# One layer of a streaming encoder on eight cores: other orders of the five instruction queues

### What does this kernel compute?

```python
h = rms_norm(x, g_in[l])
u = h @ w_in[l]
(q_a, k_a, v_a, q_idx, k_idx, w_idx, z_a,
 c_q, c_kv, k_rope, z_b, q_m, z_m) = jnp.split(u, offsets, axis=-1)
y_a = dsa_attention(q_a, k_a, v_a, q_idx, k_idx, w_idx, g_qa[l], g_ka[l], pos, topk)
y_b = mla_attention(c_q, c_kv, k_rope, w_uq[l], g_cq[l], w_ukv[l], g_ckv[l],
                    g_qb[l], g_kb[l], pos)
y_m = memory_attention(q_m, mem, g_mem[l], w_mk[l], w_mv[l], g_qm[l], g_km[l])
y = jnp.concatenate([
    y_a.reshape(B, S, A_WIDTH) * jax.nn.silu(z_a),
    y_b.reshape(B, S, B_WIDTH) * jax.nn.silu(z_b),
    y_m.reshape(B, S, M_WIDTH) * jax.nn.silu(z_m),
], axis=-1)
x = x + y @ w_out[l]
```

### What was edited?

Only the five lists in `ORDER` differ; every event stands in both, once in its list. What each event does is as before, but since the load list also sets which chunk shares a buffer with which, and the list of TensorE sets which bank a result takes, these follow it. The lists of loads, GpSimd and TensorE, in full (those of ScalarE and VectorE are changed in the same manner; on VectorE, `k_scale.0` and `k_scale.1` come before `topk.3`, and `k_scale.3` after `topk.4`, where before `k_scale.0` came after `topk.3` and the other three after `topk.4`):

```diff
     LOADS: """
-        x.0 weights.0 weights.1 weights.8 weights.9 x.1 own.0 x_own.0 weights.10 weights.2 weights.11 x.2 x.3 x.4
-        keys_own.0 weights.3 keys_own.1 keys_own.2 tab.0 weights.12 weights.4 weights.5 x.5 weights.13 keys_own.3
-        keys_own.4 weights.6 x.6 weights.14 keys_own.5 weights.15 keys_own.6 keys_own.7 weights.7 x.7 weights.16 inadm.0
-        weights.17 weights.18 weights.19 u_split.0 weights.20 weights.21 weights.22 weights.24 weights.32 u_split.1
-        weights.25 mem.0 weights.23 weights.26 weights.27 mask.0 weights.33 weights.28 mem_sum.0 weights.29 weights.30
-        weights.34 weights.31 weights.35 weights.36 weights.37 weights.40 weights.41 weights.38 weights.39 weights.42
+        x.0 weights.0 weights.8 weights.9 x.1 weights.1 weights.10 x_own.0 x.2 own.0 weights.2 weights.3 x.3 keys_own.0
+        weights.4 weights.11 keys_own.1 x.4 x.5 weights.12 keys_own.2 weights.5 weights.6 weights.13 weights.14 tab.0
+        keys_own.3 x.6 weights.15 keys_own.4 keys_own.5 keys_own.6 keys_own.7 x.7 weights.7 weights.16 weights.17
+        u_split.0 weights.18 inadm.0 u_split.1 weights.19 weights.20 weights.21 weights.22 weights.24 weights.25
+        weights.23 mem.0 weights.26 weights.27 mask.0 weights.32 weights.33 mem_sum.0 weights.28 weights.29 weights.34
+        weights.30 weights.35 weights.31 weights.36 weights.37 weights.38 weights.40 weights.41 weights.42 weights.39
         weights.43 weights.44 weights.45 weights.46 weights.47
     """,
     GPSIMD: """
-        add.1 add.2 add.3 add.4 clear.0 add.5 own_sum.0 add.6 add.7 x_sum.0 weights.16 weights.17 c_sum.0 weights.18
-        cq_sum.0 ka_sums.0 weights.19 k_sums.0 weights.20 k_sums.1 k_sums.2 weights.21 k_sums.3 weights.22 weights.32
-        weights.23 b_q_sum.0 weights.33 q_sum.0 weights.34 weights.35 weights.36 weights.37 distances.0 weights.38
-        weights.39 mem_sum.0 distances.1 distances.2 km_sums.0
+        add.1 add.2 add.3 own_sum.0 add.4 clear.0 add.5 add.6 add.7 weights.16 x_sum.0 weights.17 weights.18 c_sum.0
+        ka_sums.0 cq_sum.0 weights.19 k_sums.0 weights.20 k_sums.1 k_sums.2 weights.21 weights.22 k_sums.3 weights.23
+        b_q_sum.0 weights.32 weights.33 q_sum.0 weights.34 weights.35 weights.36 weights.37 weights.38 distances.0
+        mem_sum.0 weights.39 distances.1 distances.2 km_sums.0
     """,
...
     TENSOR: """
-        p.0.0 p.8.1 p.8.2 p.9.2 p.9.1 p.1.0 p.2.0 p.10.1 p.8.0 p.9.0 p.10.0 p.10.2 p.11.1 p.3.0 p.12.1 p.11.2 p.12.2
-        p.13.1 own_sum.0 p.11.0 p.12.0 p.13.0 p.14.0 p.15.0 p.13.2 q_idx_T.0 cq_T.0 p.14.2 p.4.0 p.5.0 x_sum.0 p.6.0
-        p.7.0 p.14.1 p.15.1 p.15.2 c_sum.0 p.16.0 kidx_T.0 p.17.0 p.18.0 cq_sum.0 rel.0 p.16.1 rel.1 rel.2 p.19.0 p.16.2
-        rel.3 p.17.1 p.17.2 p.18.2 score.0 b_kv.0 p.20.0 p.21.0 b_q.0 p.19.2 b_kv.1 p.18.1 b_kv.2 p.19.1 b_kv.3 p.20.2
-        p.22.0 p.23.0 ka_T.0 p.21.2 p.20.1 ka_T.1 ka_T.2 p.21.1 b_T.0 b_T.1 p.22.1 b_T.2 b_T.3 p.22.2 b_T.4 b_T.5 p.23.1
-        p.23.2 p.32.0 b_q_T.0 q_T.0 p.32.1 p.24.0 p.25.0 S.0 p.26.0 S.1 p.27.0 p.28.0 p.29.0 S.2 p.33.1 p.33.0 T.0 S.3
-        p.34.0 T.1 p.35.0 p.30.0 p.31.0 p.34.1 T.2 PV.0 PV.1 PV.2 p.35.1 p.36.1 p.36.0 p.37.1 p.37.0 p.38.0 p.39.0 y.0
-        p.38.1 p.39.1 S.4 S.5 T.3 p.40.0 p.41.0 PV.3 T.4 T.5 km_T.0 PV.4 S.6 PV.5 p.42.0 y.1 T.6 S.7 p.43.0 p.44.0 T.7
-        PV.6 PV.7 p.45.0 y.2 p.46.0 p.47.0
+        p.0.0 p.8.2 p.8.1 p.9.2 p.9.1 p.1.0 p.10.1 p.10.2 p.2.0 p.8.0 p.9.0 p.11.1 p.11.2 p.3.0 p.12.2 p.12.1 p.4.0
+        p.13.1 own_sum.0 p.13.2 p.10.0 p.11.0 p.12.0 p.14.1 p.13.0 p.14.0 p.15.0 p.5.0 q_idx_T.0 p.14.2 cq_T.0 p.6.0
+        x_sum.0 p.7.0 p.15.1 p.15.2 c_sum.0 cq_sum.0 p.16.0 p.17.0 kidx_T.0 p.16.1 p.18.0 p.16.2 rel.0 rel.1 p.19.0
+        rel.2 rel.3 p.17.2 p.18.2 score.0 p.17.1 b_kv.0 p.18.1 p.20.0 b_q.0 b_kv.1 p.19.2 b_kv.2 p.20.2 b_kv.3 p.19.1
+        ka_T.0 p.20.1 p.21.2 ka_T.1 ka_T.2 p.21.0 p.22.0 p.23.0 p.21.1 b_T.0 b_T.1 p.22.1 b_T.2 b_T.3 p.22.2 b_T.4 b_T.5
+        p.23.1 b_q_T.0 p.23.2 p.32.0 q_T.0 p.32.1 p.24.0 p.25.0 p.26.0 S.0 S.1 p.27.0 p.28.0 p.33.0 T.0 p.33.1 S.2 PV.0
+        p.29.0 T.1 p.34.1 p.35.1 T.2 p.34.0 p.35.0 p.30.0 PV.1 p.31.0 PV.2 p.36.1 S.3 p.36.0 p.37.0 p.38.0 p.37.1 p.38.1
+        p.39.0 y.0 p.39.1 S.4 p.40.0 T.3 S.5 p.41.0 PV.3 p.42.0 km_T.0 T.4 T.5 S.6 PV.4 PV.5 S.7 y.1 T.6 p.43.0 T.7 PV.6
+        PV.7 p.44.0 y.2 p.45.0 p.46.0 p.47.0
     """,
```

More of the change, by code:

```diff
@@ L100 @@
+        ka_sums.0 cq_sum.0 weights.19 k_sums.0 weights.20 k_sums.1 k_sums.2 weights.21 weights.22 k_sums.3 weights.23
+        b_q_sum.0 weights.32 weights.33 q_sum.0 weights.34 weights.35 weights.36 weights.37 weights.38 distances.0
+        mem_sum.0 weights.39 distances.1 distances.2 km_sums.0
     """,
     SCALAR: """
-        x.0 weights.0 weights.8 weights.1 weights.9 x.1 x.2 weights.2 weights.10 sq.0 sq.1 x.3 x.4 own_sum.0 weights.11
-        sq.2 weights.3 sq.3 weights.12 sq.4 x.5 weights.4 weights.13 weights.14 x.6 sq.5 weights.15 sq.6 weights.5
@@ L104 @@
[L104 to L108, removed]
@@ L109 @@
-        mem.3 T.1 weights.37 S.2 gates.0 T.2 weights.38 mem_sum.0 weights.39 S.3 yT.0 evac_mem.0 evac_mem.1 km_squares.0
-        km_squares.1 T.3 S.4 S.5 T.4 km_T.0 T.5 S.6 yT.1 T.6 S.7 T.7 yT.2
+        weights.0 x.0 weights.8 x.1 sq.0 weights.9 weights.10 weights.1 own_sum.0 x.2 weights.2 x.3 sq.1 weights.3 sq.2
+        weights.11 sq.3 weights.4 sq.4 x.4 weights.12 weights.13 x.5 weights.5 x.6 weights.14 weights.6 sq.5 weights.15
+        sq.6 evac_q_idx.0 weights.7 sq.7 q_idx_T.0 x.7 weights.16 cq_T.0 sq_cq.0 weights.17 evac_ckv.0 evac_ka.0
@@ new lines @@
+        evac_ka.1 evac_ka.2 evac_ka.3 sq_ka.0 sq_ka.1 sq_ka.2 kidx_T.0 weights.18 sq_ka.3 u_split.0 rel.0 rel.1 rel.2
+        rel.3 weights.19 kn.0 weights.20 vb.0 b_q.0 kn.1 vb.1 weights.21 kn.2 vb.2 kn.3 sq_b_q.0 ka_T.0 weights.22 vb.3
+        ka_T.1 ka_T.2 mem.0 evac_qam.0 sq_qam.0 b_T.0 b_T.1 weights.23 b_T.2 b_T.3 b_T.4 weights.32 evac_va.0 b_T.5
+        evac_va.1 evac_va.2 evac_va.3 mem.1 b_q_T.0 q_T.0 mem.2 weights.33 S.0 weights.34 mem.3 T.0 S.1 weights.35 S.2
+        T.1 weights.36 weights.37 T.2 weights.38 mem_sum.0 gates.0 weights.39 S.3 evac_mem.0 yT.0 evac_mem.1
@@ L111 @@
+        km_squares.0 km_squares.1 T.3 S.4 S.5 km_T.0 T.4 T.5 S.6 yT.1 S.7 T.6 T.7 yT.2
     """,
     VECTOR: """
[L113 to L116, removed]
@@ L117 @@
-        topk.3 k_scale.0 k_sums.3 topk.4 k_scale.1 k_scale.2 k_scale.3 topk.5 b_q_n.0 topk.6 mem.0 topk.7 topk.8 topk.9
-        b_q_squares.0 q_sum.0 topk.10 S.0 mem.1 topk.11 S.1 S.2 topk.12 mem.2 topk.13 topk.14 topk.15 distances.0
-        scale_gates.0 mem.3 S.3 y.0 km_sums.0 S.4 S.5 km_scale.0 scale_gates.1 S.6 y.1 S.7 scale_gates.2 y.2 out.0 out.1
+        weights.0 x.0 weights.8 x.1 weights.9 weights.1 own_scale.0 x.2 weights.10 weights.2 x.3 weights.3 weights.11
+        x.4 weights.4 weights.12 gains.0 weights.13 x.5 weights.5 x.6 own_sum.0 weights.14 weights.15 weights.6
@@ new lines @@
+        weights.7 q_idx_T.0 x.7 x_sum.0 cq_T.0 inadm.0 c_sum.0 kidx_twice.0 cq_sum.0 kr_rotate.0 kidx_T.0 ka_sums.0
+        evac_ckv.0 rel.0 rel.1 rel.2 rel.3 u_split.0 score.0 topk.0 k_sums.0 topk.1 topk.2 k_sums.1 ka_scale.0 k_sums.2
+        k_scale.0 k_scale.1 k_sums.3 b_q_squares.0 topk.3 k_scale.2 topk.4 k_scale.3 b_q_n.0 mem.0 topk.5 q_sum.0 topk.6
+        topk.7 topk.8 mem.1 topk.9 topk.10 S.0 mem.2 S.1 topk.11 S.2 topk.12 mem.3 topk.13 topk.14 topk.15 distances.0
+        scale_gates.0 S.3 y.0 km_sums.0 S.4 S.5 km_scale.0 scale_gates.1 S.6 y.1 S.7 scale_gates.2 y.2 out.0 out.1
```

### What does the profiler show before the change?

The page is one execution under the profiler, slowest core; times in us unless marked ns, Lnnn a source line. Parts: engine busy times, 40 slices in busy tenths (PEclk is TensorE's granted clock), DMA queues, the critical chain, the costliest instruction groups (busy, mean ns, idle before and its releaser), DMA issues.

```text
span 136.5 us, 2134 instructions; the slowest of 8 cores (134.6 to 136.8 us)
## 1 busy us (share of the span) xinstructions
PE 121.2 (89%) x687; PEld 81.8 (60%) x687; DVE 85.0 (62%) x173; ACT 76.4 (56%) x156; POOL 57.6 (42%) x70
## 2 busy tenths in 40 slices
PE   5967999996999999999999699997999959999850
PEld 2455637871688767957979599431747726563310
DVE  1243472528662459969888999983999990833320
ACT  4260895253753977144857569940889927655100
POOL 0000057509508147919799900391590693500000
PEclk9999999999999999999999999999999999999999
DMA  4899999999999730687360607799298892080003
GB/s 122 175 255 299 291 303 322 313 273 301 328 321 317 239 128 7 212 241 257 73 223 18 214 20 212 235 305 364 71 292 214 266 248 110 5 292 13 0 0 77
DMA packets 12269, 27.16 MB, mean 199 GB/s; under 512 B 2401, under 2 KB 4833, under 8 KB 12129
## 3 DMA queue, kind: packets, MB, share of 16 engines
q1 hardware_dynamic: 12114, 26.92, 64.7%
q10 hardware_dynamic: 144, 0.11, 0.4%
HBM read 26.76 MB, written 0.26 MB: 198 GB/s over the span
## 4 chain that ended last, share of the span: by engine, by line
PE 39%; SPq 16%; DVE 14%; DMA 11%; POOL 6%; issue 5%; ACT 4%; DVEq 0%; ACTq 0%; POOLq 0%
DMA w_raw<-in_w 11%; PE bank L1076 9%; PE bank L1053 6%; PE bank L1085 5%; PE bank L1086 4%; PE bank L1088 4%; POOL kroot L540 3%; SPq L511 3%; SPq L512 3%; SPq L517 3%; DVE mT_lo L821 3%; SPq L503 3%; SPq L473 3%; DVE score L949 2%; DVE top L948 2%
## 5 line engine op out<-in xcount | busy, mean ns | idle before, releaser
L1085 PE MATMUL bank<-w_hi,hT_hi 128*128 128x480 f32 (+1 forms) x64 | 24.0, 375 | 2.1 <-ACT w_hi L625 1.2
L555 POOL TENSOR_TENSOR w_lo<-w_raw,w_hi 128x384 fp32r<-128x384 f32 (+1 forms) x16 | 19.1, 1206 | 9.7 <-ACT w_hi L625 9.6
L1088 PE MATMUL bank<-w_lo,hT_hi 128*128 128x480 f32 (+1 forms) x64 | 23.1, 360 | 0.0
L1086 PE MATMUL bank<-w_hi,hT_lo 128*128 128x480 f32 (+1 forms) x64 | 22.9, 358 | 0.0
L625 ACT ACTIVATE w_hi<-w_raw 128x480 fp32r<-128x480 f32 (+2 forms) x24 | 13.9, 582 | 15.0 <-DMA w_raw<-in_w 14.8
L1076 PE MATMUL bank<-w_raw,own_raw 128*64 128x392 f32 (+2 forms) x96 | 19.7, 519 | 2.3 <-DMA w_raw<-in_w 2.2
L561 POOL TENSOR_TENSOR x_acc<-x_acc,x_sq 128x512 f32<-128x512 f32 x7 | 9.8, 1397 | 25.0 <-ACT x_sq L625 19.9
L1085 PEld LDWEIGHTS bank<-w_hi,hT_hi 128*128 128x128 f32 x64 | 12.0, 188 | 6.1 <-issue 3.9
L1076 PEld LDWEIGHTS bank<-w_raw,own_raw 128*64 128x64 f32 x96 | 5.7, 135 | 12.1 <-issue 5.7
L1088 PEld LDWEIGHTS bank<-w_lo,hT_hi 128*128 128x128 f32 x64 | 12.0, 188 | 1.4 <-DVE w_lo L818 0.3
L1086 PEld LDWEIGHTS bank<-w_hi,hT_lo 128*128 128x128 f32 x64 | 12.0, 188 | 0.9
(11 more groups left out here) (196 smaller groups left out, 241.7 us busy)
## 6 DMA issues: line engine op xcount, KB each, us to landing
w_raw<-in_w SPq DMA_DIRECT2D x24, 512.0 KB, 5.3
w_raw<-in_w SPq DMA_DIRECT2D x8, 388.0 KB, 7.8
xT_raw<-in_xT SPq DMA_DIRECT2D x8, 256.0 KB, 6.2
w_raw<-in_w SPq DMA_DIRECT2D x8, 256.0 KB, 3.5
w_raw<-in_w SPq DMA_DIRECT2D x8, 192.0 KB, 5.7
memT_raw<-in_memT SPq DMA_DIRECT2D x1, 1024.0 KB, 7.8
mem_nat<-in_mem SPq DMA_DIRECT2D x1, 1024.0 KB, 8.2
uq<-in_w_uq SPq DMA_DIRECT2D x1, 576.0 KB, 3.9
```

The source lines that it names most:

```text
L555: nc.gpsimd.tensor_tensor(lo_of(c), raw_of(c), hi_of(c).bitcast(F32), ALU.subtract).then_inc(lo_pool_ready, 1)
L1085: nc.tensor.matmul(bank, t_hi[:, k, tile(t)], hi[:, cols], start=(k == 0), stop=False)
L1086: nc.tensor.matmul(bank, t_lo[:, k, tile(t)], hi[:, cols], start=False, stop=False)
L1088: return closes(key, nc.tensor.matmul(bank, t_hi[:, k, tile(t)], lo[:, cols], start=False, stop=(k == KC - 1)))
```

### How fast was the old version?

| | before |
|---|---|
| time, median of 3 | 140.73 us (140.65 to 141.44) |
| the profiled execution's own time | 139.41 us |
| its spans, by core | 134.6 to 136.8 us |
| page (core of 136.5 us): TensorE busy | 121.2 us, 89% of the span |
| VectorE, ScalarE, GpSimd busy | 85.0, 76.4, 57.6 us |
| matmuls | 687 |
| loaded from HBM | 26.76 MB |

### What happened to the run time?

New time over old: 0.966, so faster.

The changed kernel takes 136.45 us (median of 4 runs, 135.38 to 136.65) against 141.06 us (median of 4, 140.65 to 141.44) for the kernel before, run beside it. The ratio is 0.966, with a 95% interval of 0.960 to 0.972: 3.4% faster, or 4.8 us of 141.06.

The account below looks back on a forecast made before the run. TensorE was taken to bound the kernel, so only its idle stretches could move the time. Credits of 3.7 us less 1.2 us of new waits gave 140.7 - 2.5 = 138.2 us, range 136.3 to 141.0 us.

Parts of the forecast that it names:

- The wait for the scaled keys: Transposes of branch B wait 1.0 us for scaled keys; VectorE does two scalings earlier; half counted, 0.5 us won.
- the high part of chunk 8: The first key product waits 1.2 us for it; its load now stands one place earlier, taken to give 0.5 us.
- the data of own product 14: Load missing for 0.84 us at 32.85; key part 14.1 and latent products 4 and 5 now precede it: 0.8 us won.
- the five waits: TensorE's waits listed on the slowest core, 6.6 us together; about that much can be won.
- Gate chunk 29: Longest wait, 1.6 us, for a load behind the memory rows; products 33 and PV.0 before it should hide it: 1.6 us.
- softmax: TensorE's waits on softmax results, 1.8 us together, change neighbours; 0.3 us counted as won.
- The way to a slower time: Chunks 28 and 39 queue behind other loads, some 2 us wait each: about 142.2 us; chance 0.12 slower by over 1%.
- New waits: Key products 10.2 and 12.2 wanted sooner, chunk 39 loaded behind chunk 42 with a late low part: 1.2 us charged.
- The early key products 10.2 and 12.2: Key products at the start, wanted sooner in the new order; part of the 1.2 us charged for new waits.

### Why was the prediction too low for the gain, and what the gain is?

**The main cause.** TensorE is the one limit of this kernel: it does the same 687 matmuls in both, and the time falls by the idle time that the new orders take out. The work is told in three parts here: the first to the sums of the key latents (47.0 us before), the second to the key transposes of branch B (82.5 us), the last to the end. TensorE's idle time behind the start fell from 7.9 to 3.0 us (medians of eight cores), its last matmul ends at 126.3 instead of 131.1 us, and the measured time fell by 3.4% (2.8% to 4.0%), about 4.8 us. The whole gain comes from the new order of the first two parts. With the five orders changed only there, the kernel took 0.961 (0.953 to 0.969) of the time of before, as little as the whole change, and TensorE ended at 126.3 us as well; with the last part changed alone (two sums of VectorE left where their inputs are ready) it took 0.998 (0.993 to 1.002). The last part is 1.0 us shorter in the changed kernel, but some 0.6 us of that came with its old order too, once the first two parts were new. The rival was that the loads set the pace, so that what is won early is handed back at later waits. With both early parts changed it was not: the idle time behind them fell from 2.7 to 2.3 us. With the first part changed alone one load did take a little back: the wait for gate chunk 29 grew from 0.4 to 1.0 us on the median core, while the idle time behind the part fell in sum.

**What bounds it: right for the faster kernels.** The prediction said that only idle stretches of TensorE can move the time. Where the time fell, it fell roughly by the idle time taken out. Where it rose, it rose by more: with TensorE's list put back alone it rose by 12.7 us for 6.6 us more idle time, and the granted clock was lower too (0.52 on core 1 in the 5 us in which a wait of 2.9 us ended).

**The wait for the scaled keys, counted half at 0.5 us: the step that was mis-sized most.** It said that VectorE scales two of the four key tiles earlier, but that GpSimd has a low part ahead of the last root. The wait, 1.0 to 1.3 us on all cores, went to zero on all, and with it waits of 0.2 us for the index keys and 0.26 us for the score, not counted at all: 1.7 us of idle time in the second part, against 0.5 us credited. With the second part alone in the new order the kernel gained 1.4% (0.6% to 2.2%), some 2.0 us. The reason given was not the one at work either: the transposes wait for the last of the four scalings, so two scalings made earlier do not help them by themselves. And the low part ahead of the last root, counted as a loss, makes that root later but the last scaling shorter by more, which the timelines of VectorE and GpSimd show. Before, on core 5:

```profile
74.51 1.38 DVE L904 TENSOR_TENSOR k_nat<-kn,kroot 128x384 f32<-128x384 f32 x1 [0.24 <-POOL kroot L540]
75.81 1.43 DVE L906 TENSOR_TENSOR k_nat<-krot,kroot 128x192 f32<-128x192 f32 x1
```

```profile
72.95 1.52 POOL L540 TENSOR_TENSOR kroot<-kss,half 128x6 f32<-128x6 f32 x1
74.45 3.64 POOL L555 TENSOR_TENSOR w_lo<-w_raw,w_hi 128x384 fp32r<-128x384 f32 x3
```

```profile
69.01 0.34 PE L1171 MATMUL bank<-ukv_hi,ckv_lo 128*128 128x384 f32 x1
...
77.29 1.08 PE L1053 MATMUL bank<-tab,k_nat 128*96 128x128 f32 x8 [1.02 <-DVE k_nat L906]
```

After, on core 5:

```profile
71.95 0.56 DVE L904 TENSOR_TENSOR k_nat<-kn,kroot 128x384 f32<-128x384 f32 x1 [0.46 <-POOL kroot L540]
72.43 0.35 DVE L906 TENSOR_TENSOR k_nat<-krot,kroot 128x192 f32<-128x192 f32 x1
```

```profile
67.41 2.01 POOL L555 TENSOR_TENSOR w_lo<-w_raw,w_hi 128x384 fp32r<-128x384 f32 x2
...
70.57 1.35 POOL L540 TENSOR_TENSOR kroot<-kss,half 128x6 f32<-128x6 f32 x1
75.37 1.01 POOL L555 TENSOR_TENSOR w_lo<-w_raw,w_hi 128x384 fp32r<-128x384 f32 x1 [3.46 <-ACT w_hi L625]
```

```profile
65.26 0.34 PE L1171 MATMUL bank<-ukv_hi,ckv_lo 128*128 128x384 f32 x1
...
73.17 1.04 PE L1053 MATMUL bank<-tab,k_nat 128*96 128x128 f32 x8
```

The last scaling is a pair of operations (lines 904 and 906). The pair took 2.7 us beside low parts of GpSimd, and 0.8 us where GpSimd was idle: the new order does two low parts before the last root, while one operation of the scaling before takes 1.39 us beside them, and leaves GpSimd idle when the last pair comes. On the other side TensorE has more to do before it wants the keys, since own product 21 (0.65 us) now stands behind the last product of the latents (line 1171) and no longer ahead of it. Counted from the end of that product, on all eight cores:

| us from the end of the last product of the latents | before | after |
|---|---|---|
| last root ready | 5.1 to 5.4 | 6.3 to 6.4 |
| scaled keys ready | 7.9 to 8.2 | 7.1 to 7.2 |
| TensorE ready for the transposes | 6.9 to 7.0 | 7.6 |

The keys come 0.7 to 1.0 us sooner and are wanted 0.6 to 0.7 us later. Each alone is less than the wait of 1.0 to 1.3 us, both together leave 0.4 us to spare. That neither would do alone is an estimate from these rows; they were not tried apart. The Trainium skill, page "SBUF — State Buffer", section "SBUF: two separate sides", has it that VectorE and GpSimd share a pair of ports, held by one of them for a whole instruction if VectorE reads two SBUF inputs and GpSimd reads SBUF too; the pair of 1.38 and 1.43 us beside the low parts, against 0.56 and 0.35 without them, agrees.

**The first part, credited with 0.5 and 0.8 us: too little by 0.9.** The prediction took two of its waits, for the high part of chunk 8 and for the data of own product 14. Both fell about as credited: the first from 1.2 to 0.45 us on core 5, the second from 0.84 us to nothing, though of the two latent products that were said to stand before own product 14 only product 4 does; product 5 stands behind it. The part ended 2.2 us earlier, and its idle time fell from 3.3 to 1.4 us. Left out were waits that are small on core 5 but not on others: TensorE waited 0.4 to 1.9 us for a low part of x on six of eight cores before, and 0.3 us on a single one after; and own products waited in all 0.7 to 2.1 us between 32 and 36 us on all cores, 0 to 0.7 us after. One core's list of waits is not the kernel's, and the five waits that the prediction added up to 6.6 us were not all of core 5's either: six more, of 0.2 to 0.5 us, made 8.6.

**Gate chunk 29, credited with 1.6 us, and softmax, 0.3 us: right where they stood, but taken from one core.** The wait for chunk 29 was 1.6 us on core 5 and 0 to 1.1 us on the others, and is gone from all. For the median core the last part became 1.0 us shorter, with the new wait for chunk 39 in it, not 1.9.

**The way to a slower time: there in kind, small in size.** It was that chunks 28 and 39, which now queue behind other loads, could each make TensorE wait some 2 us and bring the kernel to 142.2 us. Chunk 28 made it wait 1.6 us on one core, 0.2 us on another and not at all on six; chunk 39 is the next paragraph. Neither was large on all cores, and the gain of the first two parts stands against them.

**New waits, charged at 1.2 us: about right in sum, and half right in kind.** In the changed kernel chunk 39 (the last of the memory round) is loaded behind chunk 42 and TensorE waits for its high part (up to 1.67 us, on seven of eight cores) and for its low part (0.56 us on all): together 1.2 us for the median core. The early key products 10.2 and 12.2, charged too, made no wait; others of the start did, not foreseen: 0.55 to 0.76 us for the first high part of x on four cores, 0.3 to 0.95 us for a high part of the weights at 10 to 12 us on three. Behind the waits for chunk 39 the granted clock of core 2, the slowest, was 0.71 for 5 us. In the four executions of the changed kernel the slowest core's span was 134.4 us on average and the median core's 131.7; with the last part as before 131.9 and 131.0 in three. Whether chunk 39 alone makes this difference was not tried.

**The sum.** Credits of 3.7 us less 1.2 gave 2.5 us; 4.8 were measured. By the ends of the parts 0.9 us of the difference lies in the first, 1.1 in the second (0.5 credited, 1.6 measured) and 0.3 in the last. The lower end of the range, 136.3 us, lies just below the measured median of 136.45, but above what the ratio makes of the 140.73 us that the prediction started from, 135.9 us. The range was built round terms of one core that were halved for caution, and its lower end left no room for all of them to be had in full.

### What carries over to other kernels?

Where one engine is busy nine tenths of the span and its work is fixed, add up its waits over all cores and stretches, not on the slowest core: that sum is about the most that an order can give, and here it held 7.9 us, of which 4.9 went. Judge a new order as a whole: with one list of five put back the kernel was 9% slower, and with two events of one list ahead of their inputs, and the last part of all lists new, 3%. An engine that makes low parts beside another's critical operation can be what makes that operation long, so look at the duration of the operation that ends a wait, not only at its place.

### What did the runs show of the hardware?

- Two multiplications on VectorE with both inputs in SBUF (128x384 and 128x192, float32) took 1.38 and 1.43 us beside GpSimd's subtractions of 128x384 and 0.56 and 0.35 us without them.
- The granted clock of TensorE fell behind some waits of 1.7 to 3.1 us: to 0.71 for 5 us behind waits of 1.67 and 0.56 us (changed kernel, core 2), to 0.66 in the stretch with a wait of 2.5 us (last part alone, core 6), and to 0.60 and 0.71 in the 10 us round a wait of 3.1 us (old list of TensorE, core 1). Behind 1.53 and 0.56 us (last part alone with the two sums put back, core 5) it stayed at 1.00, and so it did behind 1.57 us (changed kernel, core 1), so not each such wait costs twice. The Trainium skill, page "TensorE: Matmul & The Clock Gate", section "What's actually happening", says that a monitor of how busy TensorE has been sets its clock to 1.2 or 2.4 GHz; the falls behind the waits agree.
